# Gathered rows multiplied in pairs on VectorE and summed on ScalarE, outside the one-hot part

## The diff under test

Outside the one-hot stage, the dot product by one VectorE instruction is replaced: VectorE multiplies two slots in one instruction (2048 elements to a partition), ScalarE then copies each slot onto itself with its accumulator, which gives the sum. The order of the picks is permuted so that two slots of a pair meet the right tokens. ScalarE does the sums of step r behind the store of block r + 1, and GpSimd fetches a slot anew once ScalarE has summed it. The numbers of picks in a step become multiples of two: in the first stage 1, 3, 3, 3, 4, 4 pairs (before 2, 6, 6, 6, 6, 6 picks), in the dense iterations 1 and 2 pairs by turns (before 3 picks), in the last stage 2 pairs, and 1 in the last two steps (before 4 picks). The one-hot stage keeps its single dot products.

```diff
-DOTS_FIRST = (0, 0, 0, 0, 0, 0, 2, 6, 6, 6, 6, 6)
+PAIRS_FIRST = (0, 0, 0, 0, 0, 0, 1, 3, 3, 3, 4, 4)
 DOTS_BATCH = (2, 1, 2, 1)
-DOTS_STEP = (3, 3, 3, 3, 3, 3, 3, 3)
+PAIRS_STEP = (1, 2, 1, 2, 1, 2, 1, 2)
+PAIRS_REST = (2, 2, 2, 2, 2, 2, 2, 2, 2, 2, 2, 2, 2, 2, 1, 1)
+IN_CYCLE = (0, 1, 3, 4, 2, 5)
...
+        pair = [P.h[:, GT + 2 * x:GT + 2 * x + 2] for x in range(RING // 2)]
+        plain_of = (plain[:, 0:2], plain[:, 0:2], plain[:, 2:3].broadcast_to([128, 2, D]))
...
+        def wait_done(e, n):
+
+            if n in SINGLE:
+                e.wait_ge(ga.dotted, n - SINGLE.start + 1)
+            else:
+                e.wait_ge(reduced, n + 1 if n < SINGLE.start else n + 1 - len(SINGLE))
...
-                for m in range(PICKS):
-                    if m >= RING:
-                        e.wait_ge(ga.dotted, m - RING + 1)
-                    ga.fetch(nc, P.a["peer_u"][0], m, ring[m % RING], fetched[m % RING])
+                for n in range(PICKS):
+                    if n >= RING:
+                        wait_done(e, n - RING)
+                    ga.fetch(nc, P.a["peer_u"][0], place(n), ring[n % RING], fetched[n % RING])
...
+                def sum_pair(j, number, dst):
+
+                    e.wait_ge(multiplied, number + 1)
+                    for x in range(2):
+                        at = place(2 * j + x)
+                        nc.scalar.activation(ring[(2 * j + x) % RING], ring[(2 * j + x) % RING], ACT.Copy,
+                                             accum_out=dst[:, at:at + 1]).then_inc(reduced, 1)
...
-                def quad(q, after_hi=lambda r: None):
+                def quad(q, after_hi=lambda r: None, after_store=lambda r: None):
                     for r in range(4):
                         hi(*at_block(q, r + 2))
                         after_hi(r)
                         for n in range(ND_N):
                             gelu(*at_block(q, r + 1), n)
                         store(*at_block(q, r + 1))
+                        after_store(r)
...
+                def multiply(j, before):
+
+                    x = j % (RING // 2)
+                    for r in (2 * x, 2 * x + 1):
+                        e.wait_ge(fetched[r], before * 16 + 16)
+                    v_.tensor_tensor(pair[x], pair[x], plain_of[x], ALU.mult).then_inc(multiplied, 1)
...
-                        start = dots(i, PER_A, DOTS_F, start, DOTS_STEP[r])
+                        for j in range(sum(PAIRS_STEP[:r]), sum(PAIRS_STEP[:r + 1])):
+                            multiply(DOTS_F // 2 + j, i * (PER_A // RING) + (DOTS_F + 2 * j) // RING)
                         lo(*at_block(i * Q_DENSE + GT, r + 2))
```

More of the change, by code:

```diff
@@ L1602, in experts @@
         cur = sb("cur", [128, 2, NB, 4, BATCH], F16)
-        acc = sb("acc", [128, max(2 * DOTS_SUB, sum(DOTS_STEP))])
+        acc = sb("acc", [128, 2 * DOTS_SUB])
+        acc_pairs = sb("acc_pairs", [128, 2 * sum(PAIRS_STEP)])
         wt = region[:, 0:2 * NK * SUB].rearrange("p (u j t) -> p u j t", u=2, t=SUB)
@@ L1616, in experts @@
             s, ("made", "self", "shifted", "exped", "rows", "rows_t", "picks_hi", "picks_done"))
-        cur_ready, onehot, scaled, w_summed, w_ready = map(
-            s, ("cur", "onehot", "scaled", "w_summed", "w"))
+        cur_ready, onehot, scaled, w_summed, w_ready, multiplied, reduced = map(
+            s, ("cur", "onehot", "scaled", "w_summed", "w", "multiplied", "reduced"))
         Q_DENSE = 2
@@ L1624, in experts, with place @@
         Q_REST = TAIL - W0 - Q_W
-        PER_A, PER_W = sum(DOTS_STEP), 2 * DOTS_SUB
+        PER_A, PER_W = 2 * sum(PAIRS_STEP), 2 * DOTS_SUB
         DOTS_A, DOTS_W = ND * PER_A, NSUB * DOTS_SUB
[L1627 to L1630, removed]
+        DOTS_F = 2 * sum(PAIRS_FIRST)
+        SINGLE = range(DOTS_F + DOTS_A, DOTS_F + DOTS_A + DOTS_W)
+        assert SINGLE.stop + 2 * sum(PAIRS_REST) == PICKS and sum(DOTS_BATCH) == DOTS_SUB
+        assert len(PAIRS_FIRST) == 4 * GT and len(PAIRS_STEP) == 4 * Q_DENSE and len(PAIRS_REST) == 4 * Q_REST
+        assert DOTS_F % RING == 0 and PER_A % RING == 0 and PER_W % RING == 0 and len(IN_CYCLE) == RING
+        pair = [P.h[:, GT + 2 * x:GT + 2 * x + 2] for x in range(RING // 2)]
+        plain_of = (plain[:, 0:2], plain[:, 0:2], plain[:, 2:3].broadcast_to([128, 2, D]))
+        def place(n):
+            return n // RING * RING + IN_CYCLE[n % RING]
+        def wait_done(e, n):
[3 more added lines that the diff above has]
+                e.wait_ge(reduced, n + 1 if n < SINGLE.start else n + 1 - len(SINGLE))
         def at_block(q, r):
@@ L1693, in _ @@
                     e.wait_ge(stored[u], (NK // 2 + 1) * 16)
-                e.wait_ge(ga.dotted, PICKS)
+                wait_done(e, SINGLE.stop - 1)
+                wait_done(e, PICKS - 1)
                 e.wait_ge(ga.h_out, 16)
@@ L1730, in weights, with sum_step, keep_sums @@
                     nc.scalar.activation(dst, pw[:, q % 2], ACT.Copy, scale=1.0 / G_SCALE).then_inc(w_ready, 1)
-                def quad(q, after_hi=lambda r: None):
+                def sum_pair(j, number, dst):
[4 more added lines that the diff above has]
+                                             accum_out=dst[:, at:at + 1]).then_inc(reduced, 1)
+                def sum_step(i, r):
+                    start, count = sum(PAIRS_STEP[:r]), PAIRS_STEP[r]
+                    if r == 0:
+                        e.wait_ge(ga.dots_ready, i + 1)
+                    for j in range(start, start + count):
+                        sum_pair(j, i * sum(PAIRS_STEP) + (DOTS_F // 2 + j), acc_pairs)
+                def keep_sums(i):
+                    e.wait_ge(reduced, i * PER_A + (DOTS_F + PER_A))
+                    nc.scalar.activation(ga.dots[:, bass.ds(i * PER_A + DOTS_F, PER_A)], acc_pairs[:],
+                                         ACT.Copy).then_inc(ga.dots_ready, 1)
+                def quad(q, after_hi=lambda r: None, after_store=lambda r: None):
                     for r in range(4):
@@ L1754, in _, with sum_first @@
                 store(0, 0)
+                def sum_first(b):
+                    for j in range(sum(PAIRS_FIRST[:b]), sum(PAIRS_FIRST[:b + 1])):
+                        sum_pair(j, j, ga.dots)
                 for i in range(GT):
-                    quad(i, lambda r: exponentials(2 * i + r // 2) if r % 2 == 0 and 2 * i + r // 2 < GT else None)
+                    quad(i, lambda r: exponentials(2 * i + r // 2) if r % 2 == 0 and 2 * i + r // 2 < GT else None,
+                         lambda r: sum_first(4 * i + r))
                 with e.Fori(0, ND) as i:
-                    quad(i * Q_DENSE + GT, lambda r: exponentials(i + GT) if r == 2 else None)
-                    quad(i * Q_DENSE + (GT + 1), lambda r: copy_picks(i) if r == T_STEP + 2 - 4 else None)
+                    quad(i * Q_DENSE + GT, lambda r: exponentials(i + GT) if r == 2 else None,
+                         lambda r: sum_step(i, r))
+                    quad(i * Q_DENSE + (GT + 1), lambda r: copy_picks(i) if r == T_STEP + 2 - 4 else None,
+                         lambda r: sum_step(i, 4 + r))
+                    keep_sums(i)
                 with e.Fori(0, Q_W) as i:
@@ L1770, in _, with sum_rest @@
                             store_weights(i * 2 + r // 2, r // 2)
+                def sum_rest(b):
+                    before = sum(PAIRS_REST[:b])
+                    for j in range(before, before + PAIRS_REST[b]):
+                        sum_pair(SINGLE.stop // 2 + j, SINGLE.start // 2 + j, ga.dots)
                 for q in range(W0 + Q_W, TAIL):
-                    quad(q)
+                    quad(q, after_store=lambda r: sum_rest(4 * (q - W0 - Q_W) + r))
                 for r in range(1, 4):
@@ L1928, in one_hots, with dot @@
                                      ALU.mult).then_inc(scaled, 1)
-                def dot(m, r, before, dst):
+                def dot(m, before, dst):
+                    r = m % RING
                     e.wait_ge(fetched[r], before * 16 + 16)
-                    v_.tensor_tensor_reduce(out=ring[r], in0=ring[r], in1=plain[:, m % GT], scale=1.0, scalar=0.0,
-                                            op0=ALU.mult, op1=ALU.add, accum_out=dst).then_inc(ga.dotted, 1)
+                    v_.tensor_tensor_reduce(out=ring[r], in0=ring[r], in1=plain[:, place(m) % GT], scale=1.0,
+                                            scalar=0.0, op0=ALU.mult, op1=ALU.add,
+                                            accum_out=dst).then_inc(ga.dotted, 1)
+                def multiply(j, before):
[3 more added lines that the diff above has]
+                    v_.tensor_tensor(pair[x], pair[x], plain_of[x], ALU.mult).then_inc(multiplied, 1)
                 split(0, 0)
@@ L1940, in _, with dots, keep_dots @@
                 v_.sem_inc(scaled, 2)
-                def dots(n, per, first, start, counts):
-                    m = start
+                def dots(n, start, counts):
+                    first, m = SINGLE.start, start
```

(29 more changed lines are left out.)

## The computation

```python
eidx = jnp.take_along_axis(cidx, ci, axis=-1)          # (tokens, 8 heads, 16 picks)
g = jax.nn.softmax(cs, axis=-1)
u = U[eidx]                                            # rows of 1024 floats
act = jax.nn.gelu(jnp.einsum('thkd,td->thk', u, xb))   # one dot product for each pick
wgt = (g * act).astype(xb.dtype)
return jnp.einsum('thk,thkd->td', wgt, V[eidx])
```

## Where the time went without the edit

| what | value |
| --- | --- |
| median time | 3269.85 us |
| span of the profiled execution | 3268.4 us |
| busy, whole span: TensorE, VectorE, ScalarE, GpSimd | 95%, 81%, 34%, 33% |
| 1010 to 1330 us (dense iterations): TensorE, VectorE, ScalarE busy of 320 us | 312.56, 312.35, 92.07 us |
| the same stretch: granted clock, DMA share, GB/s | 1.00, 0.94, 288 |
| 1900 to 1995 us (last picks): TensorE, VectorE, ScalarE busy of 95 us | 92.55, 79.49, 22.52 us |
| the same stretch: granted clock, DMA share, GB/s | 0.98, 1.04, 361 |
| one dense iteration (table load of its exponential to the next, 970.77 to 1040.13 us) | 69.36 us for 8 blocks |
| one block with 6 picks in the first stage (`hi` to `hi`, 925.58 to 937.72 us) | 12.14 us |

### Its profile

The page is one execution under the profiler, slowest core; times in us unless marked ns, Lnnn a source line. Parts: engine busy times, 40 slices in busy tenths (PEclk is TensorE's granted clock), DMA queues, the critical chain, the costliest instruction groups (busy, mean ns, idle before and its releaser), DMA issues. The chain is left out here.

```text
span 3268.4 us, 50756 instructions
## 1 busy us (share of the span) xinstructions
PE 3120.0 (95%) x17340; PEld 2834.7 (87%) x17340; DVE 2663.4 (81%) x4848; ACT 1095.6 (34%) x1462; POOL 1084.8 (33%) x840
## 2 busy tenths in 40 slices
PE   8999998996989999999999999799999999999998
PEld 7999977996989999999999999688888888888877
DVE  5444454888889999999999987699999999999954
ACT  6545532111322222355555522222222222222242
POOL 1111110110165555443444464233343343333300
PEclk9999998998999999999999999899999999999999
DMA  4221141110699999999999998899999999999911
GB/s 119 61 61 46 44 144 39 37 43 22 210 322 287 291 283 287 289 330 327 325 318 327 324 353 315 319 366 351 357 352 356 350 355 353 357 349 358 336 49 58
DMA packets 405707, 806.59 MB, mean 247 GB/s; under 512 B 36192, under 2 KB 260080, under 8 KB 398192
## 3 DMA queue, kind: packets, MB, share of 16 engines
q0 software_dynamic: 110592, 402.70, 36.2%
q1 hardware_dynamic: 273136, 302.08, 28.1%
q10 hardware_dynamic: 21888, 100.67, 7.8%
HBM read 690.84 MB, written 114.50 MB: 246 GB/s over the span
## 5 line engine op out<-in xcount | busy, mean ns | idle before, releaser
L1477 POOL DMA_INDIRECT h<-in_peer_u,ga_rows x384 | 564.8, 1471 | 635.5 <-DVE ea_acc L1933 461.3
L157 PE MATMUL ea_pa<-x_rest_hi,ea_uhi 128*128 128x384 f32 x2048 | 700.4, 342 | 51.7 <-DVE ea_ulo L1798 49.5
L159 PE MATMUL ea_pa<-x_rest_hi,ea_ulo 128*128 128x384 f32 x2048 | 690.0, 337 | 0.0
L158 PE MATMUL ea_pa<-x_rest_lo,ea_uhi 128*128 128x384 f32 x2048 | 689.4, 337 | 0.0
L1477 POOL DMA_INDIRECT eo_ring<-in_peer_v,ga_rows x384 | 406.8, 1059 | 683.5 <-DVE h L2243 625.7
L2243 DVE SCALAR_TENSOR_TENSOR h<-eo_ring,eo_share,h 128x1024 f32<-128x1024 f32 x384 | 490.7, 1278 | 0.0
L1933 DVE CUSTOM_DVE_ANT_0 h<-h,x_plain 128x1024 f32<-128x1024 f32 x384 | 454.5, 1217 | 32.2 <-DMA h<-in_peer_u,ga_rows 32.0
L157 PEld LDWEIGHTS ea_pa<-x_rest_hi,ea_uhi 128*128 128x128 f32 x2048 | 387.9, 189 | 59.5 <-DVE ea_ulo L1798 25.9
L158 PEld LDWEIGHTS ea_pa<-x_rest_lo,ea_uhi 128*128 128x128 f32 x2048 | 388.0, 189 | 0.0
L159 PEld LDWEIGHTS ea_pa<-x_rest_hi,ea_ulo 128*128 128x128 f32 x2048 | 387.5, 189 | 0.0
L2168 ACT ACTIVATE eo_phi<-eo_prod 128x512 fp32r<-128x512 f32 x192 | 121.7, 634 | 790.5 <-DVE eo_prod L2217 723.4
(11 more groups left out here) (361 smaller groups left out, 5782.5 us busy)
## 6 DMA issues: line engine op xcount, KB each, us to landing
ea_raw<-in_peer_u SPq DMA_DIRECT2D x512, 128.0 KB, 6.9
x_region<-in_peer_v SPq DMA_DIRECT2D x128, 512.0 KB, 10.4
act_scratch<-ea_stage ACTq DMA_DIRECT2D x128, 384.0 KB, 5.7
w_scratch<-x_region ACTq DMA_DIRECT2D x24, 2048.0 KB, 10.0
x_region<-w_scratch SPq DMA_DIRECT2D x16, 1536.0 KB, 10.9
x_region<-act_scratch SPq DMA_DIRECT2D x16, 1536.0 KB, 15.1
eo_wt<-w_scratch SPq DMA_DIRECT2D x16, 1536.0 KB, 10.7
eo_at<-act_scratch SPq DMA_DIRECT2D x16, 1536.0 KB, 14.7
```

The source lines that it names most:

```text
L157: nc.tensor.matmul(out, w[0], x[0], start=first, stop=False)
L158: nc.tensor.matmul(out, w[0], x[1], start=False, stop=False)
L159: return nc.tensor.matmul(out, w[1], x[0], start=False, stop=last)
L1477: nc.gpsimd.indirect_dma_start(out=dst, out_offset=None, in_=table, in_offset=bass.IndirectOffsetOnAxis(ap=self.rows[:, m % GT, m // GT:m ...
```

## Forecast, written ahead of the run

It took TensorE to set the last stage's pace, level with VectorE in the dense iterations; last stage +50, first stage +35 and dense iterations +20 sum to about +105 us: 3375 us, range 3325 to 3425.

## Timing with the edit

Slower: a run takes 4.2% more time than it did.

The change made the kernel slower: 3408.18 us (median of 4 runs, 3403.0 to 3413.84) against 3269.59 us before, a ratio of 1.0422 (95% interval 1.041 to 1.0435). The profiled execution has a span of 3404.9 us, 136.5 us more than before.

The account below looks back on a forecast made before the run.

Parts of the forecast that it names:

- The change frees hardly any VectorE time: VectorE: two dot products take 2.3 us a pair, one product of 2048 elements an estimated 2.2 to 2.4 us.
- waits until ScalarE gets to it, and that is behind the gelu of the block then running: Ring slots: before, fetched anew right after the dot product; now each lives longer, until ScalarE has summed it.
- Last stage, +50 us from a loop of 24.1 us for two blocks: Last stage: late refetch makes 12 us a block for 8.32, +3.7 over 14 steps, about +50 us.
- The second row's gather: Last-stage loop: the fetch was to land about 8.5 us after its issue, before multiply (2.3) and low part (1.2).
- 8.3 were counted: Last-stage loop: block s+3 was to run from E+15.8 to E+24.1, E being the end of block s+1.
- a sum costs ScalarE 1.04 us, not 1.25: Last-stage loop: sums start at about E+1 and take 1.25 us a row, reaching E+3.5.
- the landing put at 12.3 us: Last-stage loop: sums end at E+3.5 and the fetch lands at E+12.3, counted from the block's end E.
- The way to a faster kernel, gathers that land in about 5 us: Loops hide behind TensorE and VectorE gains 0.1 us a pair in dense iterations: about 3262 us; faster 0.03.
- First stage, +35 us from three and four pairs a step: First stage: three pairs make some 15 us a block for 12.1, four about 24 us twice; together about +35 us.
- Dense iterations, +20 us: Dense iterations: 0.3 to 0.5 us a block more over 48 blocks, +20 us.
- The loop of the odd steps, 27 us for three blocks: Dense iterations: the odd steps' second pair closes its loop over three blocks in some 27 us; TensorE needs 25.

## Looking back

### Why the change made the kernel slower, and where the prediction held

**The main cause is that a slot of the ring is given back too late.** The change hands the end of a slot's life from VectorE to ScalarE, and in ScalarE's stream the sums stand behind a gelu that waits for TensorE to end a block. With the products put into buffers of their own, so that a slot is free once VectorE has multiplied it, the kernel took 3314.9 us instead of 3408.2; with the sums only moved ahead of that gelu it took 3308.8 us. Either way 93 to 99 of the 139 us came back. The kernel before with nothing but the late release took 3353.7 us, 85 us more than its 3269. What the release costs inside the change (93 to 99 us) and alone (85 us) need not be equal, since pairs and sums lengthen the same loop.

**"The change frees hardly any VectorE time": right.** A product of 2048 elements takes 2283 ns in the mean; two dot products took 2.3 us, as one starts 1.15 us after another. The Trainium skill (VectorE: DVE Perf Modes, section "The TRN2 errata — SBUF-src ops pay a fixed extra latency per instruction") gives 2291 ns for an fp32 `tensor_tensor` add of 2048 elements; the trace agrees, with a median of 2291 ns for this multiply.

**A slot "waits until ScalarE gets to it, and that is behind the gelu of the block then running": right, and it is the cause:** products in their own buffers, and sums ahead of the gelu, gave back 93 and 99 us, each alone.

**Last stage, +50 us from a loop of 24.1 us for two blocks: +47.8 us and 23.9 us, but two terms were mis-sized and made up for one another, which is luck.** The second row's gather was in use 5.6 us after its issue, not 8.5, at a DMA share of 0.75 in this stage against 1.01 before; that the idler DMA engines are the reason is a reading, not a run. What the sum lacked is the clock: after 4.50 us without a matmul TensorE ran at a granted clock of 0.50, and the block took 11.2 us from its first matmul to its end where 8.3 were counted; 2.6 us of this are the slower matmuls. The Trainium skill (TensorE: Matmul & The Clock Gate, section "What's actually happening") says that 1.2 GHz is the default and that activity opens the gate to 2.4 GHz; the trace agrees, with 0.50 after the gap and 1.00 later in the same block. A smaller term was off too: a sum costs ScalarE 1.04 us, not 1.25, because the accumulator's read overlaps the sums beside it; and the landing put at 12.3 us held 0.3 us without a name (3.5 and 8.5 make 12.0), where the trace has 0.6 us from the second sum's end to the gather's issue.

**The way to a faster kernel, gathers that land in about 5 us: it nearly came, and the loop did not hide.** Gathers landed in a median of 5.8 us in the dense iterations and 6.0 us in the last stage, and the loop there still took 23.9 us where TensorE needs 16.6 us for two blocks.

**First stage, +35 us from three and four pairs a step: +37.1 us.** The blocks took 13.3, 15.4, 16.5, 25.0 and 22.9 us. The two steps with four pairs on three pair slots wait, as argued, for a slot of their own step, which comes free once a block has ended: TensorE stood still for 14.7 and 12.7 us.

**Dense iterations, +20 us: this step failed; they cost 45.6 us.** The loop of the odd steps, 27 us for three blocks, was held against TensorE's 25 us alone. But VectorE was as full as TensorE there (312.35 of 320 us busy before the change), so a wait of VectorE for a gather delays everything behind it. Waits in the dense iterations, first after (997.0 to 1460.7 us), then before (961.0 to 1379.1 us): us in total, times, longest:

```profile
DVE h L1997 <- DMA h<-in_peer_u,ga_rows: 50.2, 23, 3.3
PE ea_pa L157 <- DVE ea_ulo L1852: 38.2, 27, 3.7
...
DVE h L1933 <- DMA h<-in_peer_u,ga_rows: 0.6, 1, 0.6
PE ea_pa L157 <- DVE ea_ulo L1798: 6.8, 12, 0.9
```

VectorE waited 50 us more for gathers, and TensorE 31 us more for low parts; another 14 us are its matmuls at a lower granted clock (422.7 us busy for 409.0, clock 0.97 for 1.00). One such loop, timeline of the kernel after:

```profile
1171.99 0.49 ACT L1730 ACTIVATE ea_stage<-ea_pa 128x384 f32<-128x384 f32 x1 [3.67 <-PE ea_pa L159]
...
1174.51 0.94 POOL L1477 DMA_INDIRECT h<-in_peer_u,ga_rows  x1 [5.59 <-ACT h L1755]
...
1176.23 1.04 ACT L1755 ACTIVATE h<-h 128x1024 f32<-128x1024 f32 x1
...
1177.27 1.04 ACT L1724 ACTIVATE ea_uhi<-ea_ut 128x1024 fp32r<-128x1024 f32 x1
...
1179.57 0.94 POOL L1477 DMA_INDIRECT h<-in_peer_u,ga_rows  x1 [0.30 <-issue]
...
1183.83 2.29 DVE L1997 TENSOR_TENSOR h<-h,x_plain 128x2048 f32<-128x2048 f32 x1 [2.97 <-DMA h<-in_peer_u,ga_rows]
1188.74 2.29 DVE L1997 TENSOR_TENSOR h<-h,x_plain 128x2048 f32<-128x2048 f32 x1 [2.62 <-DMA h<-in_peer_u,ga_rows]
1190.95 1.22 DVE L1852 TENSOR_TENSOR ea_ulo<-ea_ut,ea_uhi 128x1024 fp32r<-128x1024 f32 x1
...
1193.28 0.49 ACT L1730 ACTIVATE ea_stage<-ea_pa 128x384 f32<-128x384 f32 x1 [3.67 <-PE ea_pa L159]
...
1201.07 2.28 DVE L1997 TENSOR_TENSOR h<-h,x_plain 128x2048 f32<-128x2048 f32 x1
...
1203.27 1.22 DVE L1852 TENSOR_TENSOR ea_ulo<-ea_ut,ea_uhi 128x1024 fp32r<-128x1024 f32 x1
...
1204.62 0.44 PE L157 MATMUL ea_pa<-x_rest_hi,ea_uhi 128*128 128x384 f32 x1 [3.05 <-DVE ea_ulo L1852]
```

Four sums in a row make four gathers in a row: after the block's end at 1171.99 the fourth was issued at 1179.57 and landed 9.2 us later. The low part that follows (1190.95, done 1.2 us later) is still in time, as TensorE ends the block before it only at about 1193. But VectorE has lost 5.6 us by its two waits; it then goes through its transpose, the routing, a product and the next low part without a wait, and this low part is late: TensorE stands still for 3.05 us ahead of 1204.62.

A second part has nothing to do with slots: four sums (4.2 us) stand between a block's end and the next high part. With the products in their own buffers, where slots come free at the product, VectorE waited 11.6 us for high parts in the dense iterations, which stayed 21.4 us longer than before; with the sums moved ahead of the gelu as well, it waited 2.5 us and they were 9.4 us longer. With sums of only 32 elements, behind the gelu as in the change, these iterations were 10 us shorter than with whole sums. So some 10 to 12 of the 45.6 us are the time of the sums ahead of the high part; that the late high part is the whole of it is a reading of the waits.

**The amount of ScalarE's work is a small part.** With sums over 32 of 1024 elements, 199 us less on ScalarE, the kernel took 3386.4 us in its one run, 22 us less than with whole sums.

**Not in the prediction: +7.2 us around the one-hot stage,** seen in the distances between high parts and not followed.

**What stays open: some 33 us.** With products in their own buffers and the sums ahead of the gelu, both together, the kernel took 3301.8 us. 13 us of these are in the first stage, which has 36 picks instead of 32; a block with six picks took 12.1 us there before, so up to about 8 us would be the four added picks (an estimate from that pace). 9 us are in the dense iterations, where VectorE still waited 15.5 us for gathers (0.6 before) and once, at their end, 6.4 us for ScalarE to copy the last sums away. That two rows must land before either is used may be behind the first of these waits; no run took the pairs away.

### What to carry to other kernels

When work is handed to an engine that is idle on average, look at what stands ahead of it in that engine's stream: if a buffer comes free only behind an instruction that waits for the slowest engine, the buffer lives a whole block longer, and a ring that was deep enough no longer is. Draw the loop from release to fetch to use to release, in microseconds, and compare it with the blocks that the ring spans, for every engine on the loop that is already full and not only for the slowest; add the low clock that a gap on TensorE brings. Put the work that frees a buffer ahead of the wait, or give the result a place of its own so that the buffer is free at the first reading.

### What the runs showed of the hardware that was not expected

- ScalarE's activation with an accumulator is two records, 1.04 us and 0.19 us for 1024 elements, but sums follow one another every 1.04 us: the read overlaps the sums beside it.
- A gap of 4.50 us on TensorE cost about 2.6 us more in the block behind it (granted clock 0.50 at first); over the whole last stage the granted clock was 0.85, and 0.99 before.
- Gathers of 512 KB landed in a median of 5.8 us at 255 GB/s and 6.0 us at 267 GB/s, and before in 8.5 us at 288 GB/s and 9.9 us at 362 GB/s; but in a burst of four the last still took 9.2 us.
